# A 16-row last key block in place of one padded with zeros, in the value products of two attention stages

### Which function is being tuned?

```python
T = N_META + S                      # 16 + 512 = 528 keys
cid = chunk_ids(Tp, T)              # chunks of 64; a query sees the chunks up to its own
# dsa_attention (8 heads, 2 heads of keys and values, top-k keys by an index score)
p = jax.nn.softmax(logits, axis=-1).astype(v.dtype)
o = jnp.einsum('bqgrk,bqkgd->bqgrd', p, vsel)
# diff_attention (8 heads, two maps)
a = attn_map(q1b, k1) - lam * attn_map(q2b, k2)
return jnp.einsum('bhqs,bshd->bqhd', a.astype(vb.dtype), vb)
```

### What does the change do?

The last key block is written to the place behind the whole blocks instead of to block 4, and its product reads only the rows that it has (`m_`, 16 here); for the 16 first queries that is the only product of the step. The clears on GpSimd and all waits for them are gone. The number of instructions on TensorE, ScalarE and VectorE stays.

```diff
@@ -1210,7 +1210,8 @@
                     on.wait_ge(*at(*turned_by("a", n)))
                     free_of(7, ("a_o", n))
                     for c in range(nt):
-                        q = e.matmul(PS[:, 7, 0:nq], Vk[:, c, (h // 4) * P:(h // 4 + 1) * P], pt[:, c if c < nt - 1 else 4, 0:nq],
+                        m_ = min(P, w - c * P)
+                        q = e.matmul(PS[:, 7, 0:nq], Vk[0:m_, c, (h // 4) * P:(h // 4 + 1) * P], pt[0:m_, c, 0:nq],
                                      start=(c == 0), stop=(c == nt - 1))
                     q.then_inc(*up("a_applied", n))
...
                     for c in range(nt):
-                        q = e.matmul(PS[:, 7, 0:nq], Vb[:, c, h * P:(h + 1) * P], pt[:, c if c < nt - 1 else 4, 0:nq],
-                                     start=(c == 0), stop=(c == nt - 1))
+                        m_ = min(P, w - c * P)
+                        q = e.matmul(PS[:, 7, 0:nq], Vb[0:m_, c, h * P:(h + 1) * P], pt[0:m_, c, 0:nq], start=(c == 0), stop=(c == nt - 1))
                     q.then_inc(*up("b_applied", n))
                     free_o[0] = [("b_o", n)]
...
                             def turn_va(k=k):
                                 on.wait_ge(*at("va_turned", k))
-                                on.wait_ge(*at("pad_a"))
                                 turned_v(Vk, k, banks["va", k]).then_inc(*up("Vk", k))
...
                     b, c0 = rest_at(w)
-                    on.wait_ge(*at("pad_a"))
                     on.wait_ge(*at("a_turned", n))
                     if n >= 2:
                         on.wait_ge(*at("a_applied", n - 2))
                     if whole:
                         act(pt[:, 0:whole, :], PS[:, 6, 0:whole * P].rearrange("p (t n) -> p t n", n=P), ACT.Copy)
-                    act(pt[0:rem, 4, 0:nq], PS[0:rem, b, c0:c0 + nq], ACT.Copy).then_inc(*up("a_PT_act", n))
+                    act(pt[0:rem, whole, 0:nq], PS[0:rem, b, c0:c0 + nq], ACT.Copy).then_inc(*up("a_PT_act", n))
...
-                    on.wait_ge(*at("pad_b"))
                     on.wait_ge(*at("b_turned", n))
                     if whole:
                         e.tensor_copy(pt[:, 0:whole, :], PS[:, 6, 0:whole * P].rearrange("p (t n) -> p t n", n=P))
-                    e.tensor_copy(pt[0:rem, 4, 0:nq], PS[0:rem, b, c0:c0 + nq]).then_inc(*up("b_PT", n))
+                    e.tensor_copy(pt[0:rem, whole, 0:nq], PS[0:rem, b, c0:c0 + nq]).then_inc(*up("b_PT", n))
...
             e.memset(TZ[0:64, :, T - 64:T], NEG).then_inc(*up("TZ", 0))
-            for pt in PTa:
-                e.memset(pt[:, 4, :], 0.0)
-            e.memset(Vk[:, 4, :], 0.0).then_inc(*up("pad_a"))
...
             e.memset(TZ[0:64, :, T - 64:T], NEG).then_inc(*up("TZ", 1))
-            for pt in PTb:
-                e.memset(pt[:, 4, :], 0.0)
-            e.memset(Vb[:, 4, :], 0.0).then_inc(*up("pad_b"))
```

More of the change, by code:

```diff
@@ L215 @@
     "pool_start": "u_zero",
-    "pool_a": "pad_a pad_b TZ H_scaled mask_kept mask bias qa",
+    "pool_a": "TZ H_scaled mask_kept mask bias qa",
 }
@@ L2084, in turn @@
                         act(pt[:, 0:whole, :], PS[:, 6, 0:whole * P].rearrange("p (t n) -> p t n", n=P), ACT.Copy)
-                    act(pt[0:rem, 4, 0:nq], PS[0:rem, b, c0:c0 + nq], ACT.Copy).then_inc(*up("b_PT_act", n))
+                    act(pt[0:rem, whole, 0:nq], PS[0:rem, b, c0:c0 + nq], ACT.Copy).then_inc(*up("b_PT_act", n))
                 def apply(n):
@@ L2748, in turn @@
                         e.tensor_copy(pt[:, 0:whole, :], PS[:, 6, 0:whole * P].rearrange("p (t n) -> p t n", n=P))
-                    e.tensor_copy(pt[0:rem, 4, 0:nq], PS[0:rem, b, c0:c0 + nq]).then_inc(*up("a_PT", n))
+                    e.tensor_copy(pt[0:rem, whole, 0:nq], PS[0:rem, b, c0:c0 + nq]).then_inc(*up("a_PT", n))
                 on.wait_ge(s_tz, 16)
```

### What did one profiled run look like?

The page is one execution under the profiler, slowest core; times in us unless marked ns, Lnnn a source line. Parts: engine busy times, 40 slices in busy tenths (PEclk is TensorE's granted clock), DMA queues, the critical chain, the costliest instruction groups (busy, mean ns, idle before and its releaser), DMA issues.

```text
span 2070.4 us, 45259 instructions
## 1 busy us (share of the span) xinstructions
PE 2041.5 (99%) x19426; PEld 1806.6 (87%) x19426; DVE 1610.6 (78%) x2720; ACT 1069.5 (52%) x1853; POOL 258.5 (12%) x287
## 2 busy tenths in 40 slices
PE   7999999999999999999999999999999999999999
PEld 2887788877777888898999999999988899999997
DVE  5889888888688776796679888875666668989884
ACT  4225565566451626346565554444677656554441
POOL 0000000000001100256421111111111031110000
PEclk9999999999999999999999999999999999999999
DMA  8641011111167774210167888878663027785452
GB/s 308 125 131 52 3 49 48 48 49 56 72 207 198 184 222 132 67 39 16 39 187 191 222 242 233 230 217 224 164 152 89 23 83 192 212 249 159 151 160 78
DMA packets 88631, 284.93 MB, mean 138 GB/s; under 512 B 10704, under 2 KB 13776, under 8 KB 87408
## 3 DMA queue, kind: packets, MB, share of 16 engines
q1 hardware_dynamic: 68464, 206.54, 30.8%
q0 software_dynamic: 19968, 75.51, 16.7%
HBM read 275.39 MB, written 82.12 MB: 173 GB/s over the span
## 4 chain that ended last, share of the span: by engine, by line
PE 83%; DVE 9%; ACT 4%; issue 2%; DMA 1%; POOL 1%; SPq 0%; DVEq 0%; ACTq 0%; POOLq 0%
PE PS L667 51%; PE PS L1266 16%; PE PS L852 3%; PE PS L841 2%; DVE ca L2268 2%; PE PS L1405 1%; PE PS L1374 1%; PE PS L861 1%; DVE wlo L2166 1%; PE PS L1213 1%; ACT Lb L1454 1%; PE PS L832 1%; ACT whi L1454 1%; DMA early<-in_wall 1%; PE PS L821 1%
## 5 line engine op out<-in xcount | busy, mean ns | idle before, releaser
L1454 ACT ACTIVATE whi<-raw 128x1024 fp32r<-128x1024 f32 (+3 forms) x382 | 360.0, 943 | 166.5 <-PE PS L1266 83.9
L2166 DVE TENSOR_TENSOR wlo<-raw,whi 128x1024 fp32r<-128x1024 f32 (+2 forms) x324 | 373.3, 1154 | 64.5 <-ACT whi L1454 64.1
L667 PE MATMUL PS<-hhi,whi 128*128 128x512 f32 x648 | 266.2, 411 | 0.7 <-DVE hlo L2221 0.4
L667 PE MATMUL PS<-hhi,wlo 128*128 128x512 f32 x648 | 254.7, 393 | 1.0 <-DVE wlo L2166 0.9
L667 PE MATMUL PS<-hlo,whi 128*128 128x512 f32 x648 | 253.7, 391 | 0.0
L667 PE MATMUL PS<-F_cut,whi 128*128 128x264 f32 (+1 forms) x1056 | 224.4, 321 | 0.0
L667 PE MATMUL PS<-nhi,whi 128*128 128x264 f32 (+1 forms) x1040 | 222.8, 295 | 0.3 <-DVE nlo L2534 0.3
L667 PE MATMUL PS<-nhi,wlo 128*128 128x264 f32 (+1 forms) x1040 | 211.0, 284 | 0.4 <-DVE wlo L2166 0.4
L667 PE MATMUL PS<-nlo,whi 128*128 128x264 f32 (+1 forms) x1040 | 211.0, 284 | 0.0
L2268 DVE SCALAR_TENSOR_TENSOR ca<-u,vec,ca 128x512 f32<-128x512 f32 x232 | 173.9, 750 | 5.7
L667 PEld LDWEIGHTS PS<-F_cut,whi 128*128 128x128 f32 x1056 | 162.3, 188 | 14.3
(11 more groups left out here) (413 smaller groups left out, 4507.6 us busy)
## 6 DMA issues: line engine op xcount, KB each, us to landing
raw<-in_wall SPq DMA_DIRECT2D x218, 512.0 KB, 4.5
p_rows<-in_wall POOLq DMA_DIRECT2D x32, 1280.0 KB, 7.3
raw<-p_rows SPq DMA_DIRECT2D x64, 512.0 KB, 4.5
p_rows<-in_wall POOLq DMA_DIRECT2D x64, 256.0 KB, 5.9
p_rows<-p_rows POOLq DMA_DIRECT2D x64, 256.0 KB, 5.1
raw<-in_wall SPq DMA_DIRECT2D x32, 448.0 KB, 4.7
early<-in_wall SPq DMA_DIRECT2D x16, 512.0 KB, 14.7
raw<-p_rows SPq DMA_DIRECT2D x32, 256.0 KB, 4.8
```

The lines of the kernel that those rows point to most:

```text
L667: q = e.matmul(out, cuts[a][:, k * P:(k + 1) * P], (hi_, lo_)[b][:, (slot_hi, slot_lo)[b](kr) if what[:4] == "down" else kr, lo:lo + w], s ...
L1454: return e.activation(out, src, func, **kw)
L2166: e.tensor_tensor(wlo[slot[i]][:, w], room_of(i)[:, w], whi[slot[i]][:, w].bitcast(F32), ALU.subtract).then_inc(*up("lo_dve", i))
```

### How long did it take before?

| what | before |
|---|---|
| time, median of 3 runs | 2071.7 us (2070.4 to 2073.9) |
| the profiled execution: its time | 2071.7 us |
| the profiled execution: its span | 2070.4 us |
| granted TensorE clock, mean | 0.999 |
| PE busy | 2041.5 us (99%) |
| PEld busy | 1806.6 us (87%) |
| DVE busy | 1610.6 us (78%) |
| ACT busy | 1069.5 us (52%) |
| POOL busy | 258.5 us (12%) |

### What was expected?

The prediction took TensorE's value products to bound both attentions. Row changes cost 12.2 us in 64 steps and 1.6 us in 16, less 2 us slack: +11.8 us, 2083.5 us, range 2073 to 2091.

### Did it help?

The kernel now needs 0.99% more time.

The changed kernel is slower: 2093.96 us in the median of 4 runs (2090.95 to 2095.33), against 2072.8 us in the median of 4 runs of the kernel before (2070.4 to 2075.9). The ratio is 1.0099, with a 95% interval of 1.0081 to 1.0118. Its profiled execution took 2090.53 us with a span of 2089.2 us, which is 18.8 us above the span before; it is the shortest of the five executions on record, and the medians lie 21.2 us apart. The granted TensorE clock is 0.999 in both.

The account below looks back on a forecast made before the run.

Parts of the forecast that it names:

- What bounds the kernel there: Value products of both attentions: the chain lies on PE for 83% of the span, so PE's gains or losses show.
- The removed clears and waits count 0: GpSimd, 12% of the span: both clears stand long before the first value product, so removing them gains 0 us.
- Nothing is saved by fewer rows: Last value product of each of 80 steps: 16 rows instead of 128, same columns, so it keeps its 0.29 us.
- A price of 0.19 us for going to 16 rows and back: TensorE, 64 steps with an earlier 128-row part: each pays 0.19 us for going in and out, 12.2 us together.
- About 0.1 us for the 16 steps of 16 keys, 1.6 us in all: Attention steps of only 16 keys: about 0.1 us each where they stand beside other short products, 1.6 us together.
- 2 us less for slack in the first attention: First attention: part of it has slack against GpSimd and VectorE, so 2 us is taken off the added time.
- The way to the other side: Gap at the 16-row transpose is a softmax-weight wait: about 2071 us, unchanged or barely faster; same 0.12, faster 0.06.

### Why the change made the kernel slower, and where the prediction was wrong

The main cause: in each of the 80 steps of the two attentions (a step is one head and one block of queries) TensorE now runs a product on 16 rows beside products on 128, and where the row count changes between them, the weight load no longer runs ahead of the products that still stream. The loads stand 0.31 us apart there, where they otherwise stand 0.11 us apart. The two attentions take 9.8 and 9.2 us more between their first and last value product, everything else is within 0.3 us. With only the row count of the last product set to 16, and clears, waits and placement left as they were, the kernel took 2090.7 us against 2072.2; with that product on 80 rows it took 2073.3. The rows that the change leaves out had cost nothing.

The Trainium skill, "TensorEngine Tiling (Array Packing)", section "Tiling Modes" (Key Properties), lists the array undivided and in divisions of 64 and 32 rows, and says: "Mode switching requires drain: Changing tiling mode (not just tile) drains the TensorE". The runs agree, with a price of about 0.2 us at each change here: 16 and 64 rows pay it beside 128, 80 rows do not. That it is such a mode which changes is a reading; the runs show the row counts and the late loads.

- **What bounds the kernel there.** The prediction took TensorE's products as what sets the time in both attentions, since the chain of waits lay on PE. That held: within the steps the changed kernel lost 22.0 us, and 18.8 us of it arrived at the end of the trace. The 1.3 us that it read as all waits of the second attention's value products leave out 0.4 us at the products with 4 queries; nothing in its sum hangs on that.
- **The removed clears and waits count 0.** That held. With them left in, and 16-row products, the two attentions took the same time to 0.01 us as in the changed kernel.
- **Nothing is saved by fewer rows.** That held. A second 16-row product behind the first added 0.22 us to a step for its two records, the pace of 128-row products.
- **A price of 0.19 us for going to 16 rows and back.** This is the step that failed: the mechanism was right and the term was too small. In the 64 steps with more than 16 keys the changed kernel lost 20.1 us, 0.31 us a step, where 64 times 0.19 gave 12.2 us. The prediction read its price off a 16-row transpose in the kernel before, as the two gaps in the starts on either side of it, 0.095 and 0.10 us. It left out what comes behind the second gap: the value product behind that transpose took 0.55 us for its four records, against 0.44 us behind 128-row products, since the load of its second record was no longer hidden. With these 0.11 us the same place shows 0.30 us. That transpose also has 16 columns only, and the next load came 0.11 us behind its own; behind the 16-row products with 128 columns it came after 0.305 us, and most such steps of the first attention paid 0.38 us.
- **About 0.1 us for the 16 steps of 16 keys, 1.6 us in all.** That held: they lost 0.13 us each in the first attention and 0.10 us in the second, 1.9 us together.
- **2 us less for slack in the first attention.** That held in size: 2.0 us of what its steps lost came back between them. Before, PE had waited there three times, 1.9 us in all, twice for VectorE and once for ScalarE; in the changed kernel one wait of 0.5 us was left. The prediction had not worked the figure out from rows, so that it came so near is partly luck, and no such wait was for GpSimd, which it also named. It counted no slack in the second attention, where 0.8 us came back.
- **The way to the other side**, that the gap beside the transpose was a wait for softmax weights. It did not come to pass: the loads of the changed kernel stop where the rows change, and with 80 rows they do not.

With the measured terms the sum is 20.1 + 1.9 - 2.0 - 0.8 us, 19.2 us in place of 11.8; the traces differ by 18.8 us, since the changed kernel came to its first value product 0.3 us earlier. With the price alone put right, 20.1 us in place of 12.2, the forecast would have been 2091.4 us, above the end of its range at 2091. Of the five executions of the changed kernel on record two took less than that end (2090.53 and 2090.95 us) and three took 2092.71 to 2095.33; the median of the four timed runs was 2093.96.

### What carries over to other kernels?

Padding a contraction with zero rows up to the full array was cheaper here than a short product between full ones: the rows left out save no time on TensorE, and each change between 128 rows and 64 or 16 cost about 0.2 us of lost overlap. If rows are to be left out, keep 80 or more (80 cost nothing, 64 paid, and nothing between was run), or put the short products side by side, so that the price is paid once: a second short product behind the first added only its own 0.22 us. To price a change, read the starts of the weight loads ahead of and behind it, up to the next product that is back at its pace; the two gaps in the products' own starts beside the 16-row transpose showed 0.19 of 0.30 us. And follow the delay past the next product: measured only up to that one, these steps seemed to lose 18.9 us, and the 2.8 us that came back between them stayed hidden.

### What did the runs show of the hardware?

- A product on 80 rows between products on 128 costs nothing: 2073.3 us against 2072.2, ratio 1.0003 (0.9993 to 1.0012), with loads every 0.11 us.
- A product on 64 rows costs there what one on 16 costs: 2091.2 us and 2090.7 us, with the loads 0.31 us apart at the change in both.
- Products on 16 and on 4 rows count as alike where they meet: the load of a 4-row transpose came 0.11 us behind that of a 16-row product, and 0.31 us behind that of a 64-row or a 128-row one. This rests on one kind of step, eight times in each trace.
- A change of the columns alone cost no such wait: in the second attention of the kernel before, 32 records of transposes with a stationary operand of 128 rows and 16 columns stand among such with 128 columns, and their load came at most 0.11 us behind the one ahead in all 32, with the next 0.11 us behind in 31.
- The time of a weight load of 128 columns did not follow its rows: 181 ns at the least on 16 rows and 186 ns on 128. The Trainium skill, "TensorE: Matmul & The Clock Gate", section "LDWEIGHTS (loading the stationary operand)", says that a load goes by its columns and not by its rows; the trace agrees.
